# Squared-ReLU rises: two 256-column products of a high weight tile become one of 512 columns

## The chip, the cores and the metric

The kernel runs on one NeuronCore of a Trainium2 chip. The metric is the device time of one execution in microseconds (us), as the median of the runs. The kernel before took 2520.77 us, the median of three runs that lay between 2519.71 and 2521.82.

## The reference, cut to what matters

The program is a stack of six layers on 256 tokens of width 1024. Layers 0 and 1 belong to a first block (a mixer of three kinds with a dense SwiGLU in layer 0 and a mixture of eight experts in layer 1). Layers 2 to 5 belong to a second block: differential, block-sparse, windowed and again differential attention, each followed by the same kind of MLP, with 4096 hidden units. The change touches that MLP alone:

```python
def sqrelu_mlp(h, w_up, w_down):
    a = jnp.maximum(h @ w_up, 0)
    return (a * a) @ w_down
```

## The kernel before

**Numbers in two parts.** Every product of weights and activations is done on TensorE in the type fp32r, with each operand split into a high and a low part: high is a rounded copy, low is what the rounding left. ScalarE makes the high part of a weight unit (`hi`, line 1452, tile `whi`), VectorE the low part (`lo`, line 1822, tile `wlo`). A product is three matmuls, added in PSUM: high by high, high weight by low activations, low weight by high activations. A weight unit is 1 MB, 128 partitions by 2048 numbers; SyncE loads it into one of six buffers `raw`, and there are four buffers `whi` and six `wlo`. While a unit is used, the unit four places later is split; the call `after(units)` in the streams of ScalarE and VectorE does that, and each first waits until TensorE has let go of the buffer.

**The MLP of layers 2 to 5** (`dense`) has eight groups of 512 hidden units. The first two are computed in another form, with tokens on the partitions (`step`, line 948), and turned (`turn_nat`, line 959). The six others, g = 2 to 7, go through `rise` (line 931): the weight tile of 128 by 128 is what TensorE holds, and the 256 tokens stream past it as columns, so that hidden units come out on the partitions. A group has two weight units (the first and the second half of the 1024 input channels), each with four column tiles f of 128 hidden units and four channel tiles k. For each f and k there are three matmuls of 256 columns, 96 in a group. The four results of 256 columns stand two by two in two PSUM banks, banks 0 and 1 for even groups and 2 and 3 for odd ones.

After a rise, ScalarE applies Relu from the two banks into the tile `sg` (line 1638), VectorE squares it into `h_f` (line 2465), ScalarE makes its high part `h_hi` (line 1648) and VectorE its low part `h_lo` (line 2470). `fold` (line 845) then multiplies a group with its two units of the down projection in 48 matmuls of 512 columns, into banks 4 to 7, which gather the sum over all groups.

**The order** on each engine is written out by hand. TensorE does rise 2, fold 1, rise 3, fold 2, and so on to rise 7; then `fold_last` does groups 6 and 7: for the first 128 tokens the two units of group 6 (24 matmuls) and then those of group 7, afterwards the same for the other tokens. A rise waits, from group 4 on, for the Relu of the group two places before it, which read the same banks; a fold waits for `h_lo` of its group. ScalarE, in a group: split the unit that follows the first up unit, Relu, split the one that follows the second up unit, `h_hi`, split those that follow the down units. VectorE: the low parts of the same units in the same order, with the square where ScalarE has the Relu and `h_lo` where it has `h_hi`. Each engine takes its instructions in the order written.

The dense layer 0 uses `rise` too, for its gate and up products (864 of the 3168 matmuls of line 931); the change leaves it as it is. The 24 rises of layers 2 to 5 hold the other 2304.

Of the kernel before, what the change touches and what calls it, by code (L numbers as in the profile page):

```python
# [7 lines left out]
F32R = mybir.dt.float32r  # L8
I32 = mybir.dt.int32
U32 = mybir.dt.uint32  # L10
ALU = mybir.AluOpType
# [46 lines left out]
def before(per_layer):  # L58

    return [sum(per_layer[:l]) for l in range(len(per_layer) + 1)]  # L60
# [9 lines left out]

NAT = {HYB: 1, DIFF: 2, MOBA: 2, SWA: 2}
GRP0 = before([0 if l == 1 else len(WIDTHS[KIND[l]]) - NAT[KIND[l]] for l in range(NL)])
STEP0 = before([0 if l == 1 else 4 for l in range(NL)])

NORMED0 = before([{HYB: 6, DIFF: 8}.get(k, 0) for k in KIND])
# [95 lines left out]
def build(nc, A, out, bias_scratch):  # L171
    with ExitStack() as ctx:
        def sb(name, shape, dt=F32, scope=ctx):
            return scope.enter_context(nc.sbuf_tensor(name, shape, dt))

        def sem(name):
            return ctx.enter_context(nc.semaphore(name))
# [3 lines left out]
            raw = [sb(f"raw{s}", [P, 2048], scope=loads) for s in range(NR)]  # L181
        wlo = [sb(f"wlo{s}", [P, 2048], F32R) for s in range(NR)]
        whi = [sb(f"whi{s}", [P, 2048], F32R) for s in range(NH)]
        xt_hi = sb("xt_hi", [P, KT, S], F32R)
        xt_lo = sb("xt_lo", [P, KT, S], F32R)
        x = sb("x", [P, NT, D])
        y = sb("y", [P, NT, D])
        gain = [sb(f"gain{i}", [P, D]) for i in range(3)]
# [128 lines left out]
        pool_done, pool_copied, pool_out = sem("pool_done"), sem("pool_copied"), sem("pool_out")  # L317
        pool_read, normed = sem("pool_read"), sem("parts_normed")
        act_done, h_mid, h_ready = sem("act_done"), sem("h_mid"), sem("h_ready")
        hh_ready, hl_ready = sem("hh_ready"), sem("hl_ready")  # L320
        lam_dot, lam_exp = sem("lam_dot"), sem("lam_exp")
        rope_arg, rope_sin = sem("rope_arg"), sem("rope_sin")
# [16 lines left out]
        def as_k(t, k):  # L339
            return t[:, :].rearrange("p (k f) -> p k f", k=k)  # L340
# [368 lines left out]
        def _(pe):  # L709
# [210 lines left out]
            def rise(units, b, done):  # L920
# [3 lines left out]
                for j, u in enumerate(units):  # L924
# [9 lines left out]
                                               stop=(kx == KT - 1 and i == 2), skip_group_check=True)  # L934
                    mm.then_inc(used[u % NR] if j < n - 1 else done, 1)

            def step(l, s, units):

                t, all_units = s // 2, step_units(l, s)
                for j in units:  # L940
                    u = all_units[j]
                    hi, lo = as_k(whi[u % NH], 4), as_k(wlo[u % NR], 4)
                    for k in range(4):
                        if t == 0 and k % 2 == 0:
                            split_ready(u, k // 2)
                        kx = 4 * j + k
                        for i, (a, b) in enumerate(((xt_hi, hi), (xt_lo, hi), (xt_hi, lo))):
                            mm = pe.matmul(step_bank(l, s)[:, :], a[:, kx, t * P:(t + 1) * P], b[:, k, :],  # L948
                                           start=(kx == 0 and i == 0), stop=(kx == KT - 1 and i == 2))
                    if j == 1:  # L950
                        mm.then_inc(step_done, 1)
                    elif t == 1:
                        mm.then_inc(used[u % NR], 1)
# [9 lines left out]
            def dense(l):  # L963
                k, q = KIND[l], 3 * l + 2
                hb, n0 = GRP0[l] - NAT[k], NAT0[l]
                n = len(WIDTHS[k])
                pe.wait_ge(t_lo, 4 * q + 2)
                step(l, 0, (0, 1))
                step(l, 1, (0,))
                turn(q, 1)  # L970
                step(l, 1, (1,))
                pe.wait_ge(t_lo, 4 * q + 4)
                step(l, 2, (0, 1))
                turn_nat(l, 0, 0)
                if k == HYB:
                    step(l, 3, (0, 1))
                    for g in range(1, n):
                        if g == 1:
                            pe.wait_ge(step_act, n0 + 2)
                        else:  # L980
                            pe.wait_ge(act_done, hb + g)
                        rise(PLAN.gate[l][g], 0, gate_done)
                        if g == 1:
                            turn_nat(l, 0, 1)
                        else:
                            pe.wait_ge(h_mid, hb + g)
                        rise(PLAN.up[l][g], 2, up_done)
                        if g == 1:
                            pe.wait_ge(nat_lo, n0 + 2)
                            fold(PLAN.down[l][0], 0, True)  # L990
                        elif g < n - 1:
                            pe.wait_ge(hl_ready, hb + g)
                            fold(PLAN.down[l][g - 1], g - 1, False)
                else:
                    step(l, 3, (0,))
                    turn_nat(l, 0, 1)
                    step(l, 3, (1,))

                    def second_group():
                        for t in range(NT):  # L1000
                            turn_nat(l, 1, t)

                    pe.wait_ge(nat_lo, n0 + 2)
                    fold(PLAN.down[l][0], 0, True, second_group)
                    for g in range(2, n):
                        if g >= 4:
                            pe.wait_ge(act_done, hb + g - 1)
                        rise(PLAN.up[l][g], 2 * (g % 2), up_done)
                        if g == 2:
                            pe.wait_ge(nat_lo, n0 + 4)  # L1010
                        elif g < n - 1:
                            pe.wait_ge(hl_ready, hb + g)
                        if g < n - 1:
                            fold(PLAN.down[l][g - 1], g - 1, False)
                fold_last(l)
# [416 lines left out]
        def _(act):  # L1432
# [173 lines left out]
            def dense(l):  # L1606
                k, hb = KIND[l], GRP0[l] - NAT[KIND[l]]
                ws = WIDTHS[k]
                n = len(ws)
                first, second = step_units(l, 2), step_units(l, 3)  # L1610
                step(l, 0)
                if k != HYB:
                    step(l, 1)
                after(first[:1])
                step(l, 2)
                take_nat(l, 0, 0)
                after(first[1:])
                if k == HYB:
                    after(second)
                else:  # L1620
                    take_nat(l, 0, 1)
                    after(second[:1])
                    step(l, 3)
                    after(second[1:])
                    for t in range(NT):
                        take_nat(l, 1, t)
                    after(PLAN.down[l][0])
                for g in range(NAT[k], n):
                    gate, up = PLAN.gate[l].get(g, []), PLAN.up[l][g]
                    fn, done, b = (ACT.Silu, gate_done, 0) if k == HYB else (ACT.Relu, up_done, 2 * (g % 2))  # L1630
                    after(gate if k == HYB else up[:-1])
                    act.wait_ge(done, hb + g + 1)
                    if g > NAT[k]:
                        act.wait_ge(h_mid, hb + g)
                    elif k == HYB:
                        act.wait_ge(step_mid, NAT0[l] + 2)
                    for i in range(len(up)):
                        ins = act.activation(sg[:, i * 512:(i + 1) * 512], bank[b + i][:, :], fn)
                    ins.then_inc(act_done, 1)
                    if k == HYB and g == 1:  # L1640
                        take_nat(l, 0, 1)
                    if g < n - 1:
                        after(up if k == HYB else up[-1:])
                    w = 2 * ws[g]
                    act.wait_ge(h_mid, hb + g + 1)
                    if g >= 2:
                        wait_used(act, PLAN.down[l][g - 2][-1])
                    act.activation(h_hi[:, g % 2, 0:w], h_f[:, 0:w], ACT.Copy).then_inc(hh_ready, 1)
                    after(PLAN.down[l][g - 1] if g < n - 1 else up if k == HYB else up[-1:])
                    if l == 0 and g == 1:  # L1650
                        setup()
# [153 lines left out]
        def _(dve):  # L1805
# [617 lines left out]
            def dense(l):  # L2423
# [26 lines left out]
                for g in range(NAT[k], n):  # L2450
# [2 lines left out]
                    if k == HYB and g == 1:  # L2453
                        take_nat(l, 0, 1)
                    after(up[:-1])
                    dve.wait_ge(act_done, hb + g + 1)
                    if g > NAT[k]:
                        dve.wait_ge(hl_ready, hb + g)
                    if k == HYB:
                        dve.wait_ge(up_done, hb + g + 1)  # L2460
                        for i in range(len(up)):
                            c = slice(i * 512, (i + 1) * 512)
                            ins = dve.tensor_tensor(h_f[:, c], sg[:, c], bank[2 + i][:, :], ALU.mult)
                    else:
                        ins = dve.tensor_tensor(h_f[:, 0:w], sg[:, 0:w], sg[:, 0:w], ALU.mult)
                    ins.then_inc(h_mid, 1)
                    if g < n - 1:
                        after(up[-1:])
# [94 lines left out]
```

## Time and profile before

| | us |
|---|---|
| median of three runs | 2520.77 |
| the profiled execution | 2519.64 |
| its span, first to last instruction | 2517.9 |
| TensorE matmuls busy, share of the span | 2462.2 (98%) |
| VectorE busy | 1716.1 (68%) |
| ScalarE busy | 1438.4 (57%) |
| matmuls of line 931, three groups of 1056 | 3 x 298.8 |

The profile shows one execution. A matmul's own duration includes its way through the array, so neighbours overlap: the busy times of single matmuls add up to more than the time in which they ran. What a stream of matmuls costs is read from the distance between their starts, in the timeline or from the length of a merged piece. The profiled execution took 1.74 us more than its span, and lies 1.13 us under the median of the runs.

### The profile page before, as it was taken

Reading aid. Unit: us, or ns where it says so; the run is one execution under the profiler, and the core shown is the slowest. Engines: PE = TensorE matmul, PEld = TensorE weight load, DVE = VectorE, ACT = ScalarE, POOL = GpSimd, SP = SyncE. Lnnn points to the kernel's source line nnn. Section 1 sums busy time; section 2 is a strip of 40 time slices with the busy share of each in tenths; the row PEclk is TensorE's granted clock in tenths of the full one; section 3 lists DMA queues with packets and bytes.
Section 4 is the critical chain, followed back from the end, with each engine's and each line's share of the span. In section 5 each row is a group of like instructions: output and inputs, shape, how many; then the busy total and the mean of one; then the engine's idle time right before and its main releaser. Section 6 shows DMA issues by size and latency. Waiting matters only on the chain. (4 is left out here: it accounts for less than half of the span.)

```text
span 2517.9 us, 33705 instructions
## 1 busy us (share of the span) xinstructions
PE 2462.2 (98%) x13444; PEld 2095.7 (83%) x13444; DVE 1716.1 (68%) x1892; ACT 1438.4 (57%) x1603; POOL 80.2 (3%) x94
## 2 busy tenths in 40 slices
PE   8999999999999999999999999999999999999998
PEld 6889978788888888888877789878998789887897
DVE  5565465788898898888975754566556665557654
ACT  6344353588888888888855444454444544445442
POOL 0000010000000000000000200000000000002000
PEclk9999999999999999999999999999999999999999
DMA  9156552599999999999955165452655155552552
GB/s 308 65 193 207 186 188 70 199 352 353 349 339 349 338 348 354 330 350 348 353 186 189 68 219 191 172 172 92 209 193 180 68 199 189 184 176 80 197 184 101
DMA packets 241907, 555.49 MB, mean 221 GB/s; under 512 B 10760, under 2 KB 36768, under 8 KB 241440
## 3 DMA queue, kind: packets, MB, share of 16 engines
q1 hardware_dynamic: 241696, 552.40, 63.3%
q8 instruction: 166, 2.72, 0.4%
q14 instruction: 45, 0.37, 0.0%
HBM read 551.30 MB, written 1.07 MB: 219 GB/s over the span
## 5 line engine op out<-in xcount | busy, mean ns | idle before, releaser
L1822 DVE TENSOR_TENSOR wlo<-raw,whi 128x2048 fp32r<-128x2048 f32 x488 | 1118.5, 2300 | 460.8 <-ACT whi L1452 460.1
L1452 ACT ACTIVATE whi<-raw 128x2048 fp32r<-128x2048 f32 x488 | 935.7, 1924 | 569.6 <-issue 149.0
L931 PE MATMUL bank<-xt_hi,wlo 128*128 128x256 f32 x1056 | 298.8, 283 | 0.0
L931 PE MATMUL bank<-xt_lo,whi 128*128 128x256 f32 x1056 | 298.8, 283 | 0.0
L931 PE MATMUL bank<-xt_hi,whi 128*128 128x256 f32 x1056 | 298.8, 283 | 0.0
L777 PE MATMUL bank<-whi,xt_hi 128*128 128x512 f32 (+1 forms) x528 | 204.2, 387 | 6.4 <-DVE wlo L1828 3.0
L931 PEld LDWEIGHTS bank<-xt_lo,whi 128*128 128x128 f32 x1056 | 202.6, 192 | 1.1
L931 PEld LDWEIGHTS bank<-xt_hi,whi 128*128 128x128 f32 x1056 | 202.6, 192 | 1.1
L931 PEld LDWEIGHTS bank<-xt_hi,wlo 128*128 128x128 f32 x1056 | 202.6, 192 | 0.0
L777 PE MATMUL bank<-wlo,xt_hi 128*128 128x512 f32 (+1 forms) x528 | 198.2, 375 | 0.0
L777 PE MATMUL bank<-whi,xt_lo 128*128 128x512 f32 (+1 forms) x528 | 198.2, 375 | 0.0
L845 PE MATMUL bank<-whi,h_hi 128*128 128x512 f32 x600 | 185.8, 391 | 0.0
L845 PE MATMUL bank<-whi,h_lo 128*128 128x512 f32 x600 | 185.1, 389 | 0.0
L845 PE MATMUL bank<-wlo,h_hi 128*128 128x512 f32 x600 | 184.9, 389 | 0.0
L1087 PE MATMUL bank<-whi,xt_hi 128*128 128x512 f32 (+1 forms) x384 | 144.5, 376 | 3.7 <-DVE wlo L1822 2.7
L1087 PE MATMUL bank<-whi,odd_hi 128*128 128x512 f32 (+1 forms) x384 | 144.4, 376 | 2.9 <-DVE wlo L1822 2.9
L1087 PE MATMUL bank<-wlo,odd_hi 128*128 128x512 f32 (+1 forms) x384 | 142.9, 372 | 0.0
L1087 PE MATMUL bank<-wlo,xt_hi 128*128 128x512 f32 (+1 forms) x384 | 142.8, 372 | 0.0
L1087 PE MATMUL bank<-whi,xt_lo 128*128 128x512 f32 (+1 forms) x384 | 142.8, 372 | 0.0
L1087 PE MATMUL bank<-whi,odd_lo 128*128 128x512 f32 (+1 forms) x384 | 142.7, 372 | 0.0
L845 PEld LDWEIGHTS bank<-wlo,h_hi 128*128 128x128 f32 x600 | 112.6, 188 | 23.9
L845 PEld LDWEIGHTS bank<-whi,h_lo 128*128 128x128 f32 x600 | 112.6, 188 | 23.7
(304 smaller groups left out, 4096.1 us busy)
## 6 DMA issues: line engine op xcount, KB each, us to landing
raw<-in_moe_wg SPq DMA_DIRECT2D x88, 1024.0 KB, 6.1
raw<-in_moe_wu SPq DMA_DIRECT2D x88, 1024.0 KB, 6.0
raw<-in_moe_wd SPq DMA_DIRECT2D x88, 1024.0 KB, 5.8
raw<-in_mlp_w_up SPq DMA_DIRECT2D x64, 1024.0 KB, 5.3
raw<-in_mlp_w_down SPq DMA_DIRECT2D x64, 1024.0 KB, 4.9
raw<-in_diff_w_in SPq DMA_DIRECT2D x24, 1024.0 KB, 5.4
raw<-in_w_in SPq DMA_DIRECT2D x19, 1024.0 KB, 8.0
raw<-in_moba_w_in SPq DMA_DIRECT2D x12, 1024.0 KB, 5.1
```

Source lines behind the costliest of these rows:

```text
L777: mm = pe.matmul(proj_bank(l, c, t)[:, 0:width], a[:, kx, t * P:(t + 1) * P], b[:, k, :], start=(kx == 0 and i == 0), stop=(kx == KT - 1 a ...
L845: mm = pe.matmul(bank[4 + 2 * t + half][:, :], a[:, k, t * P:(t + 1) * P], b[:, kk, half * 512:(half + 1) * 512], start=begin and i == 0, ...
L931: mm = pe.matmul(bank[b + f // 2][:, f % 2 * S:(f % 2 + 1) * S], w[:, k, f * P:(f + 1) * P], a[:, kx, :], start=(kx == 0 and i == 0 and f ...
L1087: mm = pe.matmul(bank[b][:, 0:width], a[:, kx, t * P:(t + 1) * P], w[:, k, :], start=(kx == 0 and i == 0), stop=(kx == KT - 1 and i == 2))
L1452: act.activation(whi[u % NH][:, :], raw[u % NR][:, :], ACT.Copy).then_inc(hi_ready[u % NR], 2)
L1822: dve.tensor_tensor(wlo[u % NR][:, :], raw[u % NR][:, :], whi[u % NH][:, :].bitcast(F32), ALU.subtract).then_inc(lo_ready[u % NR], 2)
```

## The change

For each f and k the two matmuls of the high weight tile, by the high and by the low activations, become one of 512 columns. For that the high and low activations become one tile `xt` whose two halves stand one after the other; the moving operand `xt[:, :, kx, :]` is two runs of 256 numbers that lie 8 KB apart in a partition. The product goes into a whole bank f: high activations in its first half, low ones in the second. The matmul of the low weight tile stays one of 256 columns and adds to the first half. So a group uses all four banks 0 to 3, and every group the same four.

The two halves of a bank have to be added before the Relu. When a column f is finished, ScalarE copies the second half into `sg`, VectorE adds the first half to it, four times in a group; then one instruction of VectorE takes the maximum with zero and multiplies by `sg` (out `h_f`). The Relu of ScalarE is gone. Rise g, from 3 on, waits for this product of group g - 1, before its first matmul. Rise 2 waits within its first unit, ahead of f = 2, for the last `h_lo` of the turned groups, because banks 2 and 3 served to turn them; before, that wait stood after rise 2.

```diff
-        xt_hi = sb("xt_hi", [P, KT, S], F32R)
-        xt_lo = sb("xt_lo", [P, KT, S], F32R)
+        xt = sb("xt", [P, 2, KT, S], F32R)
+        xt_hi, xt_lo = xt[:, 0], xt[:, 1]
...
+            def rise_wide(units, g, done):
+
+                for j, u in enumerate(units):
+                    split_ready(u, 1)
+                    hi, lo = as_k(whi[u % NH], 4), as_k(wlo[u % NR], 4)
+                    for f in range(4):
+                        if g == 2 and j == 0 and f == 2:
+                            pe.wait_ge(nat_lo, done)
+                        for k in range(4):
+                            kx = 4 * j + k
+                            pe.matmul(bank[f][:, :], hi[:, k, f * P:(f + 1) * P], xt[:, :, kx, :],
+                                      start=kx == 0, stop=False, skip_group_check=True)
+                            mm = pe.matmul(bank[f][:, 0:S], lo[:, k, f * P:(f + 1) * P], xt_hi[:, kx, :],
+                                           start=False, stop=kx == KT - 1, skip_group_check=True)
+                        if j == 1 and f < 3:
+                            mm.then_inc(column_done, 1)
+                    mm.then_inc(up_done if j else used[u % NR], 1)
...
                     for g in range(2, n):
-                        if g >= 4:
-                            pe.wait_ge(act_done, hb + g - 1)
-                        rise(PLAN.up[l][g], 2 * (g % 2), up_done)
-                        if g == 2:
-                            pe.wait_ge(nat_lo, n0 + 4)
-                        elif g < n - 1:
+                        if g >= 3:
+                            pe.wait_ge(h_mid, hb + g)
+                        rise_wide(PLAN.up[l][g], g, n0 + 4)
+                        if 2 < g < n - 1:
                             pe.wait_ge(hl_ready, hb + g)
...
+                    else:
+                        if g > NAT[k]:
+                            act.wait_ge(h_mid, hb + g)
+                        for f in range(4):
+                            if f < 3:
+                                act.wait_ge(column_done, 3 * (WIDE0[l] + g - NAT[k]) + f + 1)
+                            else:
+                                act.wait_ge(up_done, hb + g + 1)
+                            act.activation(sg[:, f * S:(f + 1) * S], bank[f][:, S:2 * S],
+                                           ACT.Copy).then_inc(column_copied, 1)
...
-                        ins = dve.tensor_tensor(h_f[:, 0:w], sg[:, 0:w], sg[:, 0:w], ALU.mult)
+                        wide = WIDE0[l] + g - NAT[k]
+                        for f in range(4):
+                            dve.wait_ge(column_copied, 4 * wide + f + 1)
+                            ins = dve.tensor_tensor(sg[:, f * S:(f + 1) * S], sg[:, f * S:(f + 1) * S], bank[f][:, 0:S],
+                                                    ALU.add)
+                        link(ins)
+                        ins = dve.scalar_tensor_tensor(out=h_f[:, 0:w], in0=sg[:, 0:w], scalar=0.0, in1=sg[:, 0:w],
+                                                       op0=ALU.max, op1=ALU.mult)
```

`link` makes VectorE wait for its own last instruction to have written.

## Rows read from the trace of the kernel before

**Rows 1.** The page: busy time, share of the span and instructions of each engine.

```profile
PE 2462.2 (98%) x13444; PEld 2095.7 (83%) x13444; DVE 1716.1 (68%) x1892; ACT 1438.4 (57%) x1603; POOL 80.2 (3%) x94
```

**Rows 2.** Windows: rise 2 to fold_last of layers 2 to 5; busy us, clock, DMA share.

```profile
1467.79:1591.41 123.62, 123.62 (x818) 114.15 (x816) 62.25 (x32) 51.74 (x37) 0.00 (x0) 1.00 0.56 188
1777.36:1901.00 123.64, 123.64 (x818) 114.15 (x817) 62.25 (x32) 51.74 (x37) 0.00 (x0) 1.00 0.57 187
2050.94:2174.60 123.66, 123.66 (x818) 114.18 (x817) 62.25 (x32) 51.73 (x37) 0.00 (x0) 1.00 0.57 187
2364.58:2488.20 123.62, 123.62 (x818) 114.14 (x816) 62.25 (x32) 51.74 (x37) 0.00 (x0) 1.00 0.55 179
```

**Rows 3.** Windows: one period of layer 2, a rise and a fold.

```profile
1490.20:1512.63 22.43, 22.43 (x145) 20.53 (x144) 11.54 (x6) 9.58 (x7) 0.00 (x0) 1.00 0.55 188
```

**Rows 4.** Chain of waits in layer 4: start us, us, engine and line, instructions merged.

```profile
2073.52 11.51 PE bank L931 x96
2085.04 10.91 PE bank L845 x48
2095.94 11.51 PE bank L931 x96
```

**Rows 5.** TensorE's timeline, fold to rise: start us, us, line, tiles, columns.

```profile
1489.76 0.62 PE L845 MATMUL bank<-wlo,h_hi 128*128 128x512 f32 x2
1490.21 0.28 PE L931 MATMUL bank<-xt_hi,whi 128*128 128x256 f32 x1
1490.33 0.28 PE L931 MATMUL bank<-xt_lo,whi 128*128 128x256 f32 x1
```

**Rows 6.** TensorE's timeline: matmuls with four-run operands; the router's with 16 columns.

```profile
1287.59 8.80 PE L1034 MATMUL bank<-minus 128*128 128x512 f32 x38
...
463.03 0.26 PE L1025 MATMUL bank<-router_hl,xt_lo 128*128 128x16 f32 x1
463.14 0.26 PE L1025 MATMUL bank<-router_hl,xt_hi 128*128 128x16 f32 x1
```

**Rows 7.** Groups by line and shape on ScalarE and VectorE: busy us, mean ns.

```profile
L1638 ACT ACTIVATE sg<-bank 128x512 f32<-128x512 f32 x57 | 30.9, 594 | 91.1 <-PE bank L931 91.1
L1489 ACT ACTIVATE h_mix<-bank 128x256 f32<-128x256 f32 x8 | 3.1, 382 | 17.8 <-PE bank L777 17.8
...
L2465 DVE TENSOR_TENSOR h_f<-sg 128x1024 f32<-128x1024 f32 x24 | 29.4, 1226 | 60.4 <-ACT sg L1638 60.4
L1928 DVE SCALAR_TENSOR_TENSOR y<-x,rstd,gain 128x1024 f32<-128x1024 f32 x18 | 23.1, 1285 | 11.9 <-POOL rstd L659 11.9
L2323 DVE TENSOR_TENSOR e_hf<-e_sg,bank 128x256 f32<-128x256 f32 x8 | 3.3, 415 | 0.0
```

**Rows 8.** ScalarE's timeline, last rise of layer 2.

```profile
1585.90 1.92 ACT L1452 ACTIVATE whi<-raw 128x2048 fp32r<-128x2048 f32 x1 [3.84 <-PE bank L931]
1591.61 1.09 ACT L1638 ACTIVATE sg<-bank 128x512 f32<-128x512 f32 x2 [3.79 <-PE bank L931]
1593.98 1.06 ACT L1648 ACTIVATE h_hi<-h_f 128x1024 fp32r<-128x1024 f32 x1 [1.29 <-DVE h_f L2465]
```

**Rows 9.** VectorE's timeline, the same stretch, and its last turned part before rise 2.

```profile
1462.73 1.29 DVE L2409 TENSOR_TENSOR h_lo<-bank,h_hi 128x512 fp32r<-128x512 f32 x2 [1.66 <-ACT h_hi L1597]
...
1587.91 2.29 DVE L1822 TENSOR_TENSOR wlo<-raw,whi 128x2048 fp32r<-128x2048 f32 x1 [3.46 <-ACT whi L1452]
1592.72 1.22 DVE L2465 TENSOR_TENSOR h_f<-sg 128x1024 f32<-128x1024 f32 x1 [2.52 <-ACT sg L1638]
1595.08 1.23 DVE L2470 TENSOR_TENSOR h_lo<-h_f,h_hi 128x1024 fp32r<-128x1024 f32 x1 [1.13 <-ACT h_hi L1648]
```

**Rows 10.** TensorE's timeline, last rise of layer 2 into fold_last.

```profile
1591.29 0.28 PE L931 MATMUL bank<-xt_hi,wlo 128*128 128x256 f32 x1
1591.41 0.63 PE L845 MATMUL bank<-whi,h_hi 128*128 128x512 f32 x2
...
1596.88 0.61 PE L845 MATMUL bank<-whi,h_hi 128*128 128x512 f32 x2
```

More of the change, by code:

```diff
@@ L72 @@
 GRP0 = before([0 if l == 1 else len(WIDTHS[KIND[l]]) - NAT[KIND[l]] for l in range(NL)])
+WIDE0 = before([0 if KIND[l] == HYB else len(WIDTHS[KIND[l]]) - NAT[KIND[l]] for l in range(NL)])
 STEP0 = before([0 if l == 1 else 4 for l in range(NL)])
@@ L319, in build @@
         act_done, h_mid, h_ready = sem("act_done"), sem("h_mid"), sem("h_ready")
+        column_done, column_copied = sem("column_done"), sem("column_copied")
         hh_ready, hl_ready = sem("hh_ready"), sem("hl_ready")
@@ L1629, in dense @@
                     gate, up = PLAN.gate[l].get(g, []), PLAN.up[l][g]
-                    fn, done, b = (ACT.Silu, gate_done, 0) if k == HYB else (ACT.Relu, up_done, 2 * (g % 2))
                     after(gate if k == HYB else up[:-1])
[L1632 to L1639, printed above, removed]
+                    if k == HYB:
+                        act.wait_ge(gate_done, hb + g + 1)
+                        if g > NAT[k]:
+                            act.wait_ge(h_mid, hb + g)
+                        else:
+                            act.wait_ge(step_mid, NAT0[l] + 2)
+                        for i in range(len(up)):
+                            ins = act.activation(sg[:, i * 512:(i + 1) * 512], bank[i][:, :], ACT.Silu)
+                        ins.then_inc(act_done, 1)
+                    else:
+                        if g > NAT[k]:
+                            act.wait_ge(h_mid, hb + g)
+                        for f in range(4):
+                            if f < 3:
+                                act.wait_ge(column_done, 3 * (WIDE0[l] + g - NAT[k]) + f + 1)
+                            else:
+                                act.wait_ge(up_done, hb + g + 1)
+                            act.activation(sg[:, f * S:(f + 1) * S], bank[f][:, S:2 * S],
+                                           ACT.Copy).then_inc(column_copied, 1)
                     if k == HYB and g == 1:
@@ L2455, in dense @@
                     after(up[:-1])
-                    dve.wait_ge(act_done, hb + g + 1)
                     if g > NAT[k]:
@@ L2459, in dense @@
                     if k == HYB:
+                        dve.wait_ge(act_done, hb + g + 1)
                         dve.wait_ge(up_done, hb + g + 1)
```

## The prediction, made before the result was known

> **What bounds the kernel now.** I read the page's busy times first: TensorE is busy for 98% of the span [rows 1]. That alone doesn't say that it is the bound, so I looked at the stage that changes. The windows of the four MLP stretches show TensorE busy for the whole of each, 123.62 of 123.62 us, at full clock, with VectorE busy for half and ScalarE for 42% of it, and the DMA engines at a share of 0.56 [rows 2]. The four stretches agree to 0.04 us. Within one, a period of a rise and a fold takes 22.43 us, in which VectorE works 11.54 and ScalarE 9.58 us [rows 3]. The chain of waits goes through TensorE alone: 11.51 us of 96 matmuls of a rise, 10.91 us of 48 of a fold, without a gap [rows 4]. So in this stage a nanosecond less between two matmuls is a nanosecond less of the whole, as long as nobody else becomes late; and what the other engines do costs nothing until TensorE has to wait for it.
>
> **What a matmul costs.** Durations of single matmuls (0.28 us) are no use, since the next starts 0.12 us later [rows 5]. From the merged pieces: 11.51 / 96 = 119.9 ns from start to start with 256 columns, 10.91 / 48 = 227.3 ns with 512 [rows 4]. The difference, 107.4 ns for 256 columns, is 0.419 ns a column; what is left, 119.9 - 107.4 = 12.5 ns, comes once with each matmul (and its weight load), whatever its width.
>
> **The change on TensorE.** The columns stay: three matmuls of 256 become one of 512 and one of 256, both 768. One weight load and one fixed part of 12.5 ns go: 3 x 119.9 = 359.7 ns become 227.3 + 119.9 = 347.2 ns. There are 32 such triples in a rise and 24 rises, 768 in all: 768 x 12.5 ns = 9.6 us, or 0.40 us in a rise, which should take 11.11 us.
>
> The trace has no matmul whose moving operand is two runs 8 KB apart, nor wide and narrow ones in turn, so I bound the pair. At one end the second run starts like a matmul of its own: 2 x 119.9 + 119.9 = 359.7 ns, and nothing is won. At the other the fixed part of the narrow one vanishes too, beside the wide one's long stream: 227.3 + 107.4 = 334.7 ns, 25.0 ns less, 19.2 us in all. The nearest row is line 1034, whose operand is four runs of 128: 38 of them in 8.80 us, (8.80 - 0.39) / 37 = 227.3 ns each, with the 0.39 us that one lasts taken off [rows 6]; the same as one run of 512. So I take 347.2 ns. The weight loads don't hinder: with 16 columns the router's matmuls, each with its load, start every 0.11 us [rows 6], so a load needs no more than that and fits under 227.3 and under 119.9 ns, as it does now. Nor does the alternation seem to: the step from the last wide matmul of a fold to a rise is the usual one (two merged from 1489.76, the rise at 1490.21, 0.45 us for two) [rows 5].
>
> One rule speaks against the size of this. The Trainium skill, "TensorE: Matmul & The Clock Gate", section "Back-to-back issue gap", gives the distance of isolated matmuls as the columns over 2.4 GHz plus about 2.5 ns. By it a matmul fewer is worth 768 x 2.5 ns = 1.9 us, an estimate. The trace shows 119.9 ns where that rule has 109.2, so here the fixed part is larger [rows 4].
>
> The same page, section "The cost: per-tile semaphore tail", puts an increment at 26.3 ns; three more in each rise would be 72 x 26.3 ns = 1.9 us. The last matmul of a rise, which signals, is followed after 0.12 us like any other [rows 10], so I count nothing.
>
> **The change on ScalarE and VectorE.** Per group, ScalarE swaps two Relus of 512 columns (1.09 us together [rows 8]) for four copies of 256, 4 x 0.38 = 1.53 us [rows 7]. VectorE gets four additions from PSUM at 0.415 us, and the square (1.226) becomes a maximum and product, by the nearest row 1.285 us [rows 7]: 1.72 us more. The periods then hold 13.3 us of VectorE and 10.0 us of ScalarE in 22.0, hidden beside TensorE. If that cover were gone, it would be (1.72 + 0.44) x 24 = 52 us. What matters is whether they come in time, at three places. E is the end of a rise.
>
> *The new wait before rises 3 to 7.* ScalarE begins 0.20 us after E (1591.61 against 1591.41) [rows 8, 10]. Three of the four copies lie before that: the columns end each 1.39 us in the second unit, at E - 4.2, E - 2.8, E - 1.4. What stands ahead of them in the queues is the weight split: ScalarE's ends at 1587.8, VectorE's at 1590.2, which is E - 1.2 [rows 8, 9]; the three additions then take until about E. The last copy ends at E + 0.58, the last addition at E + 1.02, the product at E + 2.4 with some 0.05 us for each hand-over (1593.94 to 1593.98 in rows 8 and 9). The next rise starts after a fold, at E + 10.9: slack 8.5 us. Behind these instructions on both engines stand the split for the second up unit, needed a period later, and `h_hi` and `h_lo`; ScalarE reaches that split at E + 0.6 instead of E + 1.2, so nothing moves back.
>
> *The last group.* Here only 24 matmuls of group 6 cover the chain: group 7 is touched at 1596.88, E + 5.47 [rows 10]. Before, `h_lo` is ready at 1595.08 + 1.23 = 1596.31, E + 4.90 [rows 9]. After: 2.4 + 1.06 + 1.23 and two hand-overs, E + 4.8. Slack 0.7 us, so nothing. At worst all four additions fall behind E, 1.25 us more, and TensorE waits 0.55 us in each of four layers: 2.2 us. At best nothing is won, since the wait isn't there now.
>
> *Rise 2.* The last turned part is ready at 1462.73 + 1.29 = 1464.02 [rows 9]; f = 2 comes 8 pairs after the start of rise 2, at 1467.79 + 2.78 = 1470.57 [rows 2]. Slack 6.5 us.
>
> SyncE's loads wait for the same signals of the same units as before; they follow TensorE, with the DMA engines little over half used [rows 2], and the faster rise asks for 2% more per us. The common tile `xt` costs nothing by itself.
>
> **Sum.** The profiled execution took 2519.64 us, 1.74 over its span of 2517.9: 2519.64 - 9.6 = 2510.0. The median of the runs lies 1.13 us higher, so 2520.77 - 9.6 = 2511.2 us.
>
> **Rivals.**
> *Nothing won (0.09).* The second run of the operand costs a start of its own, or the wide matmul doesn't come as one instruction: 359.7 ns remain, 2520.8 us. For it: no row has two runs 8 KB apart. Against it: four runs cost what one does [rows 6]. By the skill's 2.5 ns rule it would be 2518.9, which belongs to the same case.
> *More won (0.05).* The narrow matmul's fixed part hides beside the wide one: 334.7 ns, 2501.6 us. Against it: the first narrow one after a wide one in rows 5 is followed by the next at 0.12 us, like the others.
> *The single set of banks (0.05), slower.* Before, a rise writes into banks that were read a period ago; now TensorE waits at 20 places (rises 3 to 7 of four layers) for the product of the group just before. The price is the part of that chain that goes past 10.9 us. It decides when the chain is over 10.9 + 9.6 / 20 = 11.4 us after E; at 12 us it would be 20 x 1.1 - 9.6 = 12.4 us, 2533 us. For it: both engines work in the order written, and a weight split that has to wait for a load would hold the copies up. Against it: 2.4 us of chain, and in rows 2 no stretch differs from another, so no load is late; even both splits behind E (1.92 + 2.29) give 6.6 us.
>
> **How the numbers follow.** The forecast, 9.6 us faster, has 0.81, with small misses in it: the late last group (up to 2.2 us) and a pair a few ns off. A change of 0.2% (5.0 us) is about what this measurement can tell from none. Faster: 0.81 + 0.05 = 0.86; same 0.09; slower 0.05. The range holds a fixed part between 5 and 20 ns, 3.8 to 15.4 us won: 2505.4 to 2517.0, which leaves out the three rivals' own values, some 0.19 in all.
>
> **What would show it.** In the changed profile a rise has 64 matmuls in 11.11 us, and the period of a rise and a fold takes 22.0. If a rise has 11.5 us, the second run costs a start. If TensorE is idle ahead of a rise, released by VectorE's product, it is the banks; if it is idle in line 845 half-way through the first tokens of the last fold, it is `h_lo` of group 7. A period that shrinks with an end that doesn't would mean that something outside the MLPs took the time back, which I see no reason for.

## The result, and the profile after

The changed kernel takes 2517.63 us against 2521.55 us of the kernel before, measured side by side (medians of 22 runs each): a ratio of 0.9985, with a 95% interval from 0.9979 to 0.9990. That is 3.9 us faster, between 2.5 and 5.3; 9.6 us were forecast. The direction was right and the size was not. The time lies 0.6 us above the predicted range of 2505.4 to 2517.0; the gain itself lies just inside the range's 3.8 to 15.4 us, because the kernel before came out at 2521.55 here and not at 2520.77.

The windows of one period of the changed kernel, a rise and a fold in layer 4, answer to [rows 3]; the columns are the same.

```profile
2073.37:2095.61 22.24, 22.24 (x114) 18.84 (x113) 12.94 (x10) 9.98 (x9) 0.00 (x0) 1.00 0.57 189
```

TensorE is busy throughout, so it is still the bound and nobody keeps it waiting. VectorE went from 11.54 to 12.94 us and ScalarE from 9.58 to 9.98, all of it beside TensorE. The period should have been 22.0 us. Where it went is seen in TensorE's timeline, first at the beginning of that rise and then at its end and in the fold:

```profile
2073.37 0.39 PE L949 MATMUL bank<-xt,whi 128*128 128x512 f32 x1
2073.60 0.28 PE L951 MATMUL bank<-xt,wlo 128*128 128x256 f32 x1
2073.71 0.40 PE L949 MATMUL bank<-xt,whi 128*128 128x512 f32 x1
2073.94 0.28 PE L951 MATMUL bank<-xt,wlo 128*128 128x256 f32 x1
2074.06 0.40 PE L949 MATMUL bank<-xt,whi 128*128 128x512 f32 x1
...
2084.54 0.28 PE L951 MATMUL bank<-xt,wlo 128*128 128x256 f32 x1
2084.66 0.64 PE L847 MATMUL bank<-whi,h_hi 128*128 128x512 f32 x2
2085.14 0.63 PE L847 MATMUL bank<-whi,h_lo 128*128 128x512 f32 x2
2085.61 0.62 PE L847 MATMUL bank<-wlo,h_hi 128*128 128x512 f32 x2
2086.06 0.62 PE L847 MATMUL bank<-whi,h_hi 128*128 128x512 f32 x2
2086.53 0.63 PE L847 MATMUL bank<-whi,h_lo 128*128 128x512 f32 x2
```

The rise runs from 2073.37 to 2084.66, 11.29 us, where 11.11 were forecast: 11.29 / 32 = 352.8 ns for a wide and a narrow matmul together, not 347.2. And the first fold matmuls after it come two in 0.48, 0.47, 0.45, 0.47 us, where two take 0.45 later on. So a fold takes 22.24 - 11.29 = 10.95 us (10.94 in the chain of waits below) instead of 10.91 [rows 4]. A rise wins 0.22 us, the fold behind it gives back 0.03 to 0.04.

From the start of rise 2 in layer 2 to the end, which is windows of the kernel before and then of the changed one, the gain is 1050.10 - 1045.56 = 4.54 us, 24 times 0.19:

```profile
1467.80:2517.90 1050.10, 1036.01 (x6001) 897.29 (x5999) 604.05 (x780) 471.70 (x588) 28.55 (x44) 1.00 0.48 163
```

```profile
1470.24:2515.80 1045.56, 1031.49 (x5233) 856.92 (x5231) 637.92 (x876) 481.04 (x636) 28.50 (x44) 1.00 0.49 163
```

The profiled execution as a whole is only 2519.64 - 2517.68 = 1.96 us shorter, because it came to that rise 2.44 us later (1470.24 against 1467.80), through instructions that the change leaves alone. Some 0.9 us of this arose near 1301 us, as the windows from 1299 to 1306 us show, first of the kernel before and then of the changed one:

```profile
1299.00:1306.00 7.00, 6.26 (x28) 5.18 (x29) 6.43 (x9) 2.81 (x3) 1.51 (x1) 1.00 0.01 2
1299.00:1306.00 7.00, 5.42 (x21) 4.26 (x20) 6.37 (x11) 2.98 (x4) 1.51 (x1) 0.76 0.00 0
```

The granted clock of TensorE is 1.00 before and 0.76 after: behind a wait of 1.57 us for VectorE, which both kernels have, the changed one ran for a while at the lower level, 1.2 GHz. The rest is spread over the time ahead of that, and what caused it is not shown. The executions differ there: of the experiments below, which keep the order of instructions ahead of rise 2, the one with one run came to that rise at 1470.04 and the one with one turn at 1467.62. If every run of the changed kernel carried the whole delay, the medians would lie some 2 us apart, outside the interval of 2.5 to 5.3.

### The profile page after: what moved, and what is told of

Same layout as the page of the kernel before. It is cut to its first block and busy times, and to the rows that moved or that the text cites. A ratio compares the mean times of both kernels' runs of the same rounds, so it can differ in the third digit from the quotient of the medians.

```text
span 2515.8 us, 32313 instructions
## 1 busy us (share of the span) xinstructions
PE 2458.8 (98%) x12676; PEld 2057.3 (82%) x12676; DVE 1750.3 (70%) x1988; ACT 1448.1 (58%) x1651; POOL 80.1 (3%) x94
## 5 line engine op out<-in xcount | busy, mean ns | idle before, releaser
L779 PE MATMUL bank<-whi,xt 128*128 128x512 f32 (+1 forms) x1056 | 314.4, 382 | 6.5 <-DVE wlo L1856 3.0
L949 PE MATMUL bank<-xt,whi 128*128 128x512 f32 x768 | 272.0, 399 | 0.0
L779 PEld LDWEIGHTS bank<-whi,xt 128*128 128x128 f32 x1056 | 191.6, 190 | 49.1 <-issue 11.8
L1105 PE MATMUL bank<-whi,xt 128*128 128x512 f32 (+1 forms) x768 | 222.7, 375 | 4.0 <-DVE wlo L1850 3.0
L951 PE MATMUL bank<-xt,wlo 128*128 128x256 f32 x768 | 216.0, 281 | 0.0
L779 PE MATMUL bank<-wlo,xt 128*128 128x512 f32 (+1 forms) x528 | 198.9, 377 | 0.0
L949 PEld LDWEIGHTS bank<-xt,whi 128*128 128x128 f32 x768 | 144.5, 188 | 35.4
L1105 PEld LDWEIGHTS bank<-whi,xt 128*128 128x128 f32 x768 | 138.1, 189 | 29.2 <-issue 5.1
L951 PEld LDWEIGHTS bank<-xt,wlo 128*128 128x128 f32 x768 | 145.4, 189 | 0.9
L1105 PE MATMUL bank<-wlo,xt 128*128 128x512 f32 (+1 forms) x384 | 143.1, 373 | 0.0
L847 PEld LDWEIGHTS bank<-whi,h_hi 128*128 128x128 f32 x600 | 110.2, 188 | 21.5
L779 PEld LDWEIGHTS bank<-wlo,xt 128*128 128x128 f32 x528 | 100.2, 190 | 18.3
```

Of the source, the lines that this page charges most:

```text
L779: mm = pe.matmul(proj_bank(l, c, t)[:, 0:width], a[:, kx, t * P:(t + 1) * P], b[:, k, :], start=(kx == 0 and i == 0), stop=(kx == KT - 1 a ...
L847: mm = pe.matmul(bank[4 + 2 * t + half][:, :], a[:, k, t * P:(t + 1) * P], b[:, kk, half * 512:(half + 1) * 512], start=begin and i == 0, ...
L949: pe.matmul(bank[f][:, :], hi[:, k, f * P:(f + 1) * P], xt[:, :, kx, :], start=kx == 0, stop=False, skip_group_check=True)
L951: mm = pe.matmul(bank[f][:, 0:S], lo[:, k, f * P:(f + 1) * P], xt_hi[:, kx, :], start=False, stop=kx == KT - 1, skip_group_check=True)
L1105: mm = pe.matmul(bank[b][:, 0:width], a[:, kx, t * P:(t + 1) * P], w[:, k, :], start=(kx == 0 and i == 0), stop=(kx == KT - 1 and i == 2))
```

## Experiments

Two theories stood against each other. A: the second run of the moving operand costs a start, part of one, 5.6 ns each. B: what costs is the turn from a narrow matmul to a wide one, wherever the operands lie. Each experiment changes TensorE's order or operands in the rises of layers 2 to 5, and nothing else unless it is said.

### One run instead of two

The activations of layers 2 to 5 lie in the same memory in another order, so that the 512 numbers of the wide matmul stand side by side; every reader and writer of them follows.

```diff
+        pairs = xt[:, :, :, :].rearrange("p c k s -> p (c k s)").rearrange("p (k c s) -> p k c s", k=KT, c=2)
...
-                            pe.matmul(bank[f][:, :], hi[:, k, f * P:(f + 1) * P], xt[:, :, kx, :],
+                            pe.matmul(bank[f][:, :], hi[:, k, f * P:(f + 1) * P], pairs[:, kx, :, :],
```

> The changed kernel with another layout of the activations in layers 2 to 5: for each channel tile the 256 high and the 256 low numbers lie side by side, so the moving operand of the wide matmul is one run of 512 and not two runs 8 KB apart. Order and count of matmuls are the same. In the changed kernel a rise takes 11.29 us, 352.8 ns for a wide and a narrow matmul, where 347.2 were forecast. Theory A, the second run of the operand costs the missing 5.6 ns: the pair goes to 347.2 ns, the rise to 11.11 us, the time down by some 4.3 us. Theory B, the cost comes from turning from a narrow to a wide matmul, wherever the operand lies: 352.8 ns and 11.29 us stay, and the time too.

One run took 2517.49 us, as the changed kernel. The chain of waits of the changed kernel and then of this one, folds of layer 4 (start, length, line):

```profile
2084.83 10.94 PE bank L847 x48
2107.06 10.94 PE bank L847 x48
```

```profile
2084.65 10.94 PE bank L853 x48
2106.88 10.94 PE bank L853 x48
```

Both have 22.23 us from fold to fold (this view lets a piece begin when its releaser ends, here 0.17 us after its first start). The single steps agree too:

```profile
2073.20 0.39 PE L955 MATMUL bank<-xt,whi 128*128 128x512 f32 x1
2073.42 0.28 PE L957 MATMUL bank<-xt,wlo 128*128 128x256 f32 x1
2073.53 0.40 PE L955 MATMUL bank<-xt,whi 128*128 128x512 f32 x1
2073.77 0.28 PE L957 MATMUL bank<-xt,wlo 128*128 128x256 f32 x1
```

A wide and a narrow one from 2073.20 to 2073.53, as from 2073.37 to 2073.71 above. Theory A falls.

### Everything wide

```diff
-                            mm = pe.matmul(bank[f][:, 0:S], lo[:, k, f * P:(f + 1) * P], xt_hi[:, kx, :],
+                            mm = pe.matmul(bank[f][:, :], lo[:, k, f * P:(f + 1) * P], xt[:, :, kx, :],
```

> The changed kernel with the matmul of the low weight tile made wide too: it goes over high and low activations, 512 columns with the same two runs, so that the product of the two low parts, which the others leave out, is added. A rise then has 64 matmuls, all of 512 columns with a two-run operand, and no turns. Theory A (second run, 5.6 ns each): 64 x 232.9 ns = 14.91 us a rise. Theory B (turn): 64 x 227.3 ns = 14.55 us, as in a fold. The whole gets slower by 24 x 3.3 us = 78 us or more by both, near 2597 us.

It took 2592.57 us, 4 us under the 2597 expected. The chain of waits, two folds:

```profile
2102.86 10.88 PE bank L847 x48
2128.24 10.88 PE bank L847 x48
```

A period of 25.38 us has 112 matmuls, all of 512 columns: 226.6 ns each, 64 in a rise 14.50 us. Not 14.91, and not even the 14.55 that theory B expected, since the 227.3 ns that I had taken from the folds held a turn. Two runs, and high and low weights by turns, cost nothing as long as all matmuls are equally wide. The fold, too, is 0.03 us shorter than in the kernel before [rows 4], since no narrow matmul goes ahead of it.

### Four and four

```diff
                         for k in range(4):
                             kx = 4 * j + k
                             pe.matmul(bank[f][:, :], hi[:, k, f * P:(f + 1) * P], xt[:, :, kx, :],
                                       start=kx == 0, stop=False, skip_group_check=True)
+                        for k in range(4):
+                            kx = 4 * j + k
                             mm = pe.matmul(bank[f][:, 0:S], lo[:, k, f * P:(f + 1) * P], xt_hi[:, kx, :],
```

> The changed kernel with another order inside a column tile: the four wide matmuls of a unit first, then its four narrow ones, so a rise has 8 turns from narrow to wide in place of 32. Theory A (second run): every wide matmul costs its 5.6 ns as before, 11.29 us in a rise. Theory B (turn): 11.11 us plus 8 turns; at 5.6 ns each 11.15 us; at the 26 ns that the fold lost after a rise of narrow matmuls alone in the kernel before, 11.32 us. The fold after it takes 10.93 to 10.94 us by both.

The chain of waits, two folds and the first blocks of the rise ahead of them:

```profile
2076.96 0.91 PE bank L949 x4
2077.87 0.47 PE bank L953 x4
2078.34 0.93 PE bank L949 x4
2079.27 0.47 PE bank L953 x4
2079.74 0.93 PE bank L949 x4
...
2088.16 10.93 PE bank L847 x48
2110.29 10.93 PE bank L847 x48
```

A period takes 22.13 us, 0.10 less than the changed kernel: a rise of 11.20 and a fold of 10.93. That is between the two numbers that theory B left open, and against the 11.29 of theory A. The first block of wide matmuls, which follows a fold, takes 0.91 us; the later ones, which follow narrow ones, take 0.93: the loss stands behind the turn. One run took 2519.91 us, more than the changed kernel's 2517.63 although its period is shorter. Windows of its trace show where that comes from: from the start of rise 2 in layer 2 to the end it takes 1043.08 us, 2.48 less than the changed kernel and 24 times 0.10, but it came to that rise at 1474.97, 4.73 later. Part of this is TensorE's clock again: from 960 to 975 us, where TensorE stood idle for 2.57 us, the granted clock is 0.89, so partly at 1.2 GHz, and 1.00 in the changed kernel. So this run's time doesn't speak against the period; 22 runs of the changed kernel lie between 2515.75 and 2522.14.

### One turn in a rise

The first unit does its 16 wide matmuls and then its 16 narrow ones; the second the narrow ones first, so that wide ones come last, ahead of the fold.

```diff
+                    for part in ((narrow, wide) if j else (wide, narrow)):
+                        mm = part()
+                    mm.then_inc(up_done if j else used[u % NR], 1)
```

> The changed kernel with another order inside a rise: in the first unit the 16 wide matmuls and then the 16 narrow ones, in the second unit the 16 narrow ones and then the 16 wide, column by column. A rise has one turn from narrow to wide, the fold follows upon wide ones, and the columns end 0.91 us apart. Theory A (second run): 11.29 us a rise, and the time of the changed kernel, 2517.6 us, or 0.7 us less for the fold. Theory B (turn): 11.11 us plus one turn of some 0.03, 11.14 us, and a fold of 10.90: a period of 22.04 us against 22.23, 24 x 0.19 = 4.6 us less than the changed kernel, near 2513.0 us, 0.3% faster than the kernel before.

It took 2509.55 us (median of five runs, beside 2521.22 us of the kernel before): a ratio of 0.9957, with an interval from 0.9944 to 0.9971, 11.7 us faster (7.3 to 14.1). That interval lies wholly under the changed kernel's. Theory B had expected some 2513.0 us, 3.5 more. The trace from the start of rise 2 in layer 2 to the end takes 1039.82 us, 5.7 less than the changed kernel and 10.3 less than the kernel before, so the order of the matmuls is worth those 5.7. In the profiled executions the rest, 2.6 of 8.4 us, stands ahead of that rise, in instructions that the two kernels share. The chain of waits, a fold, a rise in its three blocks, and the next fold:

```profile
2078.91 10.88 PE bank L847 x48
2089.79 3.63 PE bank L951 x16
2093.41 3.83 PE bank L961 x32
2097.25 3.65 PE bank L951 x16
2100.90 10.88 PE bank L847 x48
```

The period is 21.99 us, the rise 11.11 us, both as the prediction had them for the change itself. The last block is the one behind the turn: 3.65 us where the first takes 3.63. The columns of bank f now end 0.91 us apart, and nothing else came late: the windows of this rise and fold show TensorE busy throughout.

```profile
2089.79:2100.90 11.11, 11.11 (x65) 9.84 (x65) 5.67 (x5) 4.99 (x5) 0.00 (x0) 1.00 0.59 190
2100.90:2111.78 10.88, 10.88 (x50) 9.01 (x49) 7.37 (x5) 5.11 (x4) 0.00 (x0) 1.00 0.59 193
```

### Why a turn costs: narrow matmuls of 288 and 384 columns

```diff
-                            mm = pe.matmul(bank[f][:, 0:S], lo[:, k, f * P:(f + 1) * P], pairs[:, kx, 0, :],
+                            mm = pe.matmul(bank[f][:, 0:288], lo[:, k, f * P:(f + 1) * P],
+                                           pairs[:, kx].rearrange("p c s -> p (c s)")[:, 0:288],
```

and the same with 384.

> The first experiment's kernel (operand in one run, wide and narrow in turns) with 288 columns in the narrow matmul in place of 256, the last 32 over low activations, so that it adds a small part of the low-by-low product. The turn is shown; open is why it costs. Theory C: the weights of the next wide matmul have to be loaded while the narrow one runs, and a load of some 111 ns (the router's step) doesn't fit under 256 columns (107 ns by 0.419 ns each) but under 288 (121 ns). Then the turn costs nothing: a pair takes 226.7 + 133.3 = 360 ns, a rise 11.52 us, the fold after it 10.88 us. Theory D: any turn to a longer matmul costs its 6 to 8 ns: 366 to 368 ns, 11.7 to 11.8 us a rise, the fold 10.93 to 10.94.

> As the one with 288 columns, with 384 in the narrow matmul. By theory C a pair takes 226.7 + 173.4 = 400 ns, a rise 12.80 us, the fold after it 10.88 us. By theory D 406 to 408 ns, 13.0 to 13.1 us, the fold 10.93 to 10.94. If 288 columns still pay for the turn and 384 don't, the load needs longer than the router's step says.

They took 2527.94 and 2556.89 us. The chain of waits with 288 columns, then with 384:

```profile
2092.35 10.89 PE bank L853 x48
2114.86 10.89 PE bank L853 x48
```

```profile
2083.63 10.89 PE bank L853 x48
2107.53 10.89 PE bank L853 x48
```

Periods of 22.51 and 23.90 us, so rises of 11.62 and 13.01: 363 and 406 ns a pair. Theory C wanted 360 and 400 with nothing lost; 384 columns leave far more room for a weight load than 288 and lose more in the rise, so C, with its load of 111 ns, falls. Theory D has 406 to 408 right for 384 and is too high for 288. The folds speak the other way: both take 10.89 us, next to the 10.88 of theory C and not the 10.93 to 10.94 of theory D, so at that border a narrow matmul of 288 or 384 columns costs 0.01 us where one of 256 cost 0.06. Neither theory holds as it stands, and what a turn is made of stays open.

The runs allow a table. The all-wide kernel gives 226.7 ns for a wide matmul (226.67 over four periods); the rise of the kernel before gives 119.9 for one of 256 columns [rows 4]; between the two lie 0.417 ns a column. For 288 and 384 columns the price is read off that line, since no run has a stream of one such width alone. What a period takes beyond its columns at these prices, divided by its turns from narrow to wide:

| kernel | narrow matmuls ahead of a turn | turns in a period | lost in a turn, ns |
|---|---|---|---|
| changed, and one run | 1 | 32 | 8 |
| four and four | 4 | 8 | 20 |
| one turn | 32 | 1 | 23 |
| before | 96 | 1 | 28 |
| 288 columns | 1 | 32 | 4 |
| 384 columns | 1 | 32 | 7 |

For the changed kernel: 22.233 - 80 x 0.2267 - 32 x 0.1199 = 0.26 us in 32 turns. A longer block of narrow ones costs more at its end, but far less than in proportion, so what counts is how many blocks there are.

## Why the prediction was wrong

**The step that failed** is the price of the pair, where the alternation was put at nothing: "Nor does the alternation seem to", with a row of the wide to narrow side alone. What the runs showed in its place is a loss of some 8 ns at each turn from narrow to wide, 32 times in a period. The wide to narrow side is free, or better: in the changed kernel the first narrow matmul of the rise starts the next 0.11 us later. The other side stood in the trace too, right behind the lines shown [rows 10]. The kernel before, its timeline of TensorE, the first folds after a rise:

```profile
1591.88 0.62 PE L845 MATMUL bank<-whi,h_lo 128*128 128x512 f32 x2
1592.34 0.62 PE L845 MATMUL bank<-wlo,h_hi 128*128 128x512 f32 x2
1592.80 0.61 PE L845 MATMUL bank<-whi,h_hi 128*128 128x512 f32 x2
1593.25 0.62 PE L845 MATMUL bank<-whi,h_lo 128*128 128x512 f32 x2
1593.70 0.62 PE L845 MATMUL bank<-wlo,h_hi 128*128 128x512 f32 x2
```

From 1591.41 on, two take 0.47, 0.46, 0.46, 0.45, 0.45 us. Some 28 ns lost once per rise are invisible in a piece of 10.91 us, and the change turned that one place into 32. The pair was forecast at 347.2 ns and took 352.8: 5.6 x 768 = 4.3 us of the 9.6. The longer tail in the folds took up to 24 x 0.04 = 0.9 us more. That leaves 4.4 us, beside 4.54 in the trace and 3.9 in the medians. Neither bound was passed; the value taken between them was wrong, as the nearest row showed only matmuls of one width.

**A misread price in it.** 227.3 ns for a wide matmul was 226.7 plus a turn, so the fixed part is 119.9 - 256 x 0.417 = 13.2 ns and not 12.5.

**What held.** The columns and the count: with one turn in a rise the time is the forecast one, 11.11 us. That the two agree to 0.01 us is partly luck, as the wide matmul was priced 0.6 ns too high and the rise's one turn at nothing: 32 x (226.67 + 119.9) ns are 11.09 us, and the turn adds 0.02. So the fixed part of a matmul is really saved when one goes away, and the 2.5 ns that the Trainium skill gives for isolated matmuls ("TensorE: Matmul & The Clock Gate", "Back-to-back issue gap") are too little here: 768 x 2.5 ns would be 1.9 us, an estimate, and the kernel with one turn won 24 x (22.42 - 21.99) = 10.3 us in its periods.

The work on the other engines cost nothing. The groups by line of the changed kernel, copies, additions, and the product:

```profile
L1666 ACT ACTIVATE sg<-bank 128x256 f32<-128x256 f32 x96 | 36.4, 379 | 63.5 <-PE bank L951 63.5
...
L2496 DVE TENSOR_TENSOR sg<-sg,bank 128x256 f32<-128x256 f32 x96 | 36.0, 417 | 17.1 <-ACT sg L1666 17.1
...
L2499 DVE SCALAR_TENSOR_TENSOR h_f<-sg 128x1024 f32<-128x1024 f32 x24 | 29.4, 1225 | 0.8
```

0.379 and 0.417 us were counted as 0.38 and 0.415 [rows 7]; the product is 0.06 shorter than its nearest row. The last group of layer 2, VectorE's timeline, with the rise ending at 1592.69:

```profile
1591.53 1.08 DVE L2496 TENSOR_TENSOR sg<-sg,bank 128x256 f32<-128x256 f32 x3
1593.32 0.42 DVE L2496 TENSOR_TENSOR sg<-sg,bank 128x256 f32<-128x256 f32 x1 [0.71 <-ACT sg L1666]
1593.77 1.23 DVE L2499 SCALAR_TENSOR_TENSOR h_f<-sg 128x1024 f32<-128x1024 f32 x1
1596.12 1.23 DVE L2505 TENSOR_TENSOR h_lo<-h_f,h_hi 128x1024 fp32r<-128x1024 f32 x1 [1.13 <-ACT h_hi L1676]
```

The product is ready at 1595.00, 2.3 us after the end of the rise (2.4 forecast), `h_lo` at 1597.35, 4.7 us after it (4.8 forecast, 4.9 before) [rows 9], and TensorE touches it at 5.5, as before [rows 10]. From rise 2 in layer 2 to the end, the list of TensorE's waits has no line of a rise or a fold. So the single set of banks, the rival on the slower side, didn't come into play; nor did the second run of the operand, by the first experiment.

## What to carry to other kernels

Where TensorE is the bound, read its price per matmul from the distance of starts in a long stream, and read what happens at the borders between streams as well, on both sides: a cost that stands there once is multiplied when a change interleaves the two. Joining two matmuls that share a weight tile saved the fixed part of one, 13 ns, but mixing widths one by one gave half of it back; the same matmuls in blocks of one width kept it all. An edit of the order alone, without any change to what is computed, was worth more in a period (22.23 to 21.99 us) than the joining in its first form (22.42 to 22.23). Against the kernel before, the times are 0.43% lower with it and 0.15% without.

## What the runs showed of the hardware that was not expected

A matmul of 512 columns that follows a narrower one starts the next one later than 226.7 ns, for several matmuls in a row: 4 to 8 ns are lost in a turn after one narrow matmul, and 20 to 28 after four or more. A turn from wide to narrow showed no loss, and the runs rule out three causes: the place of the operand (one run or two, the same to 0.01 us in a period), changing between high and low weights (all wide, no loss), and the bank written (the folds pay, in other banks). A weight load of some 111 ns doesn't explain it alone either, since 384 columns lose more in a rise than 288. But the border into the fold, where these two widths lose 0.01 us and 256 columns 0.06, shows that the width of the narrow matmul matters. The cause was not found.
